# FFN up-projection by seven block products, weight sums on VectorE, down-projection in a stage of its own

## What was changed

The tokens are cut into two halves of 544 (512 prompt and 32 sample tokens, in chunks of 256 and 288 columns), and D into two halves of four blocks. A pair is gate tile i and value tile i. With the tile (gate or value) and the half of D, a pair's weights are a 2 by 2 block matrix, and so are the normed tokens by half of D and half of the tokens. Pairs 0 to 2 are made plainly, in eight block products (four outputs of eight blocks of D). Pairs 3 to 21 are made in seven block products by the Strassen-Winograd scheme: four sums of token blocks are made once, behind the first pairs, four sums of weight blocks are made on VectorE for each pair, and four outputs come from products that accumulate in PSUM, three snapshots of a running sum that ScalarE copies to SBUF, and three additions on VectorE. The convolution now works on a whole tile of 1090 columns.

The gated tiles go to DRAM. Behind the last pair the down product runs as a stage of its own, in thirds of three token tiles. It sums over all 22 blocks in PSUM and loads w_down once for each third, together with the tokens of g. x1 is stored to DRAM before the FFN, as its place holds token sums, and loaded back in the first third.

The diff is cut to its core; the removed rounds are those of the kernel above.

```diff
+        def weight_sums(dve, i, raw, w, lo_before):
+
+            dve.wait_ge(raw5_in[i % 2], 64 * (i // 2 + i % 2))
+            if w:
+                dve.wait_ge(lo_w, lo_before)
+            a11, a12, a21, a22 = raw[:, 0, 0:512], raw[:, 0, 512:D], raw[:, 1, 0:512], raw[:, 1, 512:D]
+            s2, s1, s3, s4 = (stemp[:, x, :] for x in range(4))
+            dve.tensor_tensor(s1, a21, a22, ALU.add).then_inc(s_done, 1)
+            dve.tensor_tensor(s3, a11, a21, ALU.subtract).then_inc(s_done, 1)
+            dve.wait_ge(s_done, 4 * w + 1)
+            dve.tensor_tensor(s2, s1, a11, ALU.subtract).then_inc(s_done, 1)
+            dve.wait_ge(s_done, 4 * w + 3)
+            dve.tensor_tensor(s4, a12, s2, ALU.subtract).then_inc(s_done, 1)
+
+        HI_OPS = [(0, 2, lambda raw: raw[:, 0, :]),
+                  (2, 2, lambda raw: stemp[:, 0:2, :].rearrange("p x n -> p (x n)")),
+                  (4, 1, lambda raw: stemp[:, 2, :]),
+                  (5, 1, lambda raw: raw[:, 1, 512:D]),
+                  (6, 1, lambda raw: stemp[:, 3, :])]
...
+        NF = FF // P
+        ORDER = [0, 1, 2, 3, 8, 4, 5, 6, 7]
+        LAST = NI - 1
...
+        FIRST7 = 3
+        NW = NF - FIRST7
+        COLS = [(0, 256), (256, 544)]
+        DB = (6, 7)
...
+        OPS = {name: at(f"ops_{name}", [P, 2, 4, 544], F32R, where) for name, where in
+               (("B11", zone), ("B21", zone + BLOCK), ("B12", zone + 2 * BLOCK), ("B22", zone + 3 * BLOCK), ("T3", zone + 4 * BLOCK),
+                ("T1", x1_at), ("T2", x1_at + BLOCK), ("T4", zone + 2 * BLOCK))}
...
+        raws = [wraw, wraw_odd]
...
+        def unit(w, u, n=1):
+            return w[:, u // 2, 512 * (u % 2):512 * (u % 2 + n)]
...
+        def full_product(pe, i, q, chunk):
+            x, h = (0, 0, 1, 1)[q], (0, 1, 1, 0)[q]
+            c0, c1_ = COLS[chunk]
+            out = psum[:, 2 * q + chunk, 0:c1_ - c0]
+            for k in range(KT):
+                b = OPS[("B11", "B12", "B21", "B22")[2 * (k // 4) + h]]
+                ws = slice(P * k, P * k + P)
+                for n, (w, y) in enumerate(((whi, 0), (whi, 1), (wlo, 0))):
+                    mm = pe.matmul(out, w[:, 2 * x, ws], b[:, y, k % 4, c0:c1_], start=(k == 0 and n == 0),
+                                   stop=(k == KT - 1 and n == 2))
+            return mm
...
+            @block.sync
+            def _(sp):
+                sp.dma_start(gain[:, :], a["norm2_g"][0:1, :].to_broadcast([P, D])).then_inc(s5["gain_in"], 16)
+                for pos, t in enumerate(ORDER):
+                    sp.wait_ge(dn4_ev, 18 * LAST + 2 * pos + 2)
+                    sp.dma_start(scr["x1"][t, 0:rows(t), :], x1[0:rows(t), t, :]).then_inc(x1_out, 16)
...
+            PRODUCTS = [("P1", 0, "B11", 0, 1), ("P2", 1, "B21", 1, 1), ("P6", 2, "T2", 0, 2), ("P5", 3, "T1", 2, 2),
+                        ("P7", 4, "T3", 0, 3), ("P4", 5, "T4", 0, 4), ("P3", 6, "B22", 2, 5)]
+            SUMS = [("T1", "B12", "B11"), ("T2", "B22", "T1"), ("T3", "B22", "B12"), ("T4", "B21", "T2")]
+
+            def region(i, b):
+                return (3 * (i - FIRST7) + b) % 4
...
+                def store_g(i):
+                    sp.wait_ge(g_done, i + 1)
+                    sp.dma_start(scr["g"][i, :, 0:SEQ], cvv[:, 0:SEQ]).then_inc(g_out, 16)
+                    sp.dma_start(scr["g"][i, :, SEQ:T], cvv[:, SEQ + 2:UPC - 2]).then_inc(g_out, 16)
+
+                def load_step(n):
+                    q, k = step_of(n)
+                    if n < 2:
+                        sp.wait_ge(lo_w, ops_before(NF - 2) + 4)
+                    else:
+                        sp.wait_ge(lo5, 2 * n - 2)
+                    rows_ = w_down[:, k, :]
+                    for h in range(2):
+                        sp.dma_start(wraw[:, n % 2, 512 * h:512 * h + 512], rows_[:, 512 * h:512 * h + 512]).then_inc(step_in[n % 2], 16)
+                    if n < 2:
...
+                    sp.wait_ge(g_out, 32 * (k + 1) if q == 0 else 32 * NF)
+                    sp.dma_start(graw[:, n % 2, 0:gcols(q)], scr["g"][k, :, 384 * q:384 * q + gcols(q)]).then_inc(step_in[n % 2], 16)
+
+                def load_back(t):
+                    if t == 0:
+                        sp.wait_ge(pr_done, products_before(NF))
+                        sp.dma_start(fgain[:, :], a["final_g"].rearrange("(a n) -> a n", a=1).to_broadcast([P, D])).then_inc(back_in, 16)
+                    if t < NT - 1:
+                        sp.dma_start(x1[:, t, :], scr["x1"][t]).then_inc(back_in, 16)
+                    else:
+                        sp.dma_start(x1s[0:DEC, :], scr["x1"][t, 0:DEC, :]).then_inc(back_in, 16)
...
+                load_pair(1)
+                for i in range(NF):
+                    if i:
+                        store_g(i - 1)
+                    if i + 2 < NF:
+                        load_pair(i + 2)
+                    elif i == NF - 2:
+                        load_step(0)
+                        load_step(1)
+                    else:
+                        load_step(2)
+                for n in range(3, 7):
+                    load_step(n)
+                store_g(NF - 1)
...
+                def weights_hi(i, n):
+                    u, wide, src = hi_op(i, n)
+                    act.wait_ge(raw5_in[i % 2], 64 * (i // 2 + i % 2))
+                    if i < FIRST7:
+                        act.wait_ge(pr_done, products_before(i - 1) + 2 + 2 * n)
+                    elif i == FIRST7:
+                        act.wait_ge(pr_done, products_before(i - 1) + (2, 2, 4, 4, 4)[n])
+                    else:
+                        act.wait_ge(pr_done, products_before(i - 1) + (2, 4, 5, 6, 7)[n])
+                    if i >= FIRST7 and n in (1, 2, 4):
+                        act.wait_ge(s_done, 4 * (i - FIRST7) + 4)
+                    act.activation(unit(whi, u, wide), src, ACT.Copy).then_inc(hi_w, 1)
...
+                def token_hi(n):
+                    act.wait_ge(t_sum, 3 * n + 3)
+                    act.activation(OPS[SUMS[n][0]][:, 0], tsum[:, :, :], ACT.Copy).then_inc(t_hi, 1)
+
+                def snapshot(i, x):
+                    w = i - FIRST7
+                    act.wait_ge(pr_done, products_before(i) + (1, 3, 5)[x])
+                    if w:
+                        act.wait_ge(cadd, 3 * (w - 1) + (1, 3, 2)[x])
+                    r = region(i, 0)
+                    act.activation(snap[x][:, :, :], psum[:, 2 * r:2 * r + 2, 0:288], ACT.Copy).then_inc(snap_ev, 1)
...
+                def c21(i):
+                    act.wait_ge(pr_done, products_before(i) + 6)
+                    act.wait_ge(cv_done, 2 * i)
+                    r = region(i, 0)
+                    act.activation(up_prompt(1, 0), prompt_of(r), ACT.Copy)
+                    act.activation(up_sample(1, 0), sample_of(r), ACT.Copy).then_inc(c21_ev, 1)
...
+                def step_hi(n):
+                    q, _ = step_of(n)
+                    act.wait_ge(step_in[n % 2], 48 * (n // 2 + 1))
+                    if n >= 5:
+                        act.wait_ge(dk_done, n - 4)
+                    else:
+                        act.wait_ge(pr_done, products_before(NF - 1) + (2, 4, 6, 7, 7)[n])
+                    if n in (3, 4):
+                        act.wait_ge(cadd, 3 * NW)
+                    act.activation(whi[:, n % 5, :], wraw[:, n % 2, :], ACT.Copy).then_inc(hi5, 1)
+                    if n >= 3:
+                        act.wait_ge(dk_done, n - 2)
+                    act.activation(gk[:, n % 3, 0:gcols(q)], graw[:, n % 2, 0:gcols(q)], ACT.Copy).then_inc(hi5, 1)
...
+                for i in range(FIRST7, NF):
+                    if i == FIRST7:
+                        full_evac(i - 1, 3)
+                        tails(i - 1)
+                        token_hi(i)
+                        weights_hi(i, 2)
+                        weights_hi(i, 3)
+                        weights_hi(i, 4)
+                    else:
+                        weights_hi(i, 3)
+                        weights_hi(i, 4)
+                        tails(i - 1)
+                    snapshot(i, 0)
+                    if i + 1 < NF:
+                        weights_hi(i + 1, 0)
+                    else:
+                        step_hi(0)
+                    if i > FIRST7:
+                        sigmoid(i - 1)
+                    snapshot(i, 1)
+                    state(i)
+                    if i == NF - 1:
+                        step_hi(1)
+                    snapshot(i, 2)
+                    if i + 1 < NF:
+                        weights_hi(i + 1, 1)
+                        weights_hi(i + 1, 2)
+                    else:
+                        step_hi(2)
+                    c21(i)
+                tails(NF - 1)
+                step_hi(3)
+                sigmoid(NF - 1)
+                step_hi(4)
+                act.wait_ge(ft_ready, 1)
...
+                def token_sum(n):
+                    name, one, other = SUMS[n]
```

(276 more changed lines are left out.)

692 lines of the change are left out of this document (278 added, 414 removed).

## The program it belongs to

```python
x = x + (jax.nn.sigmoid(g_attn) * a + jax.nn.sigmoid(g_conv) * c) @ w_out
up, new_ffn = causal_dwconv(rmsnorm(x, norm2_g) @ w_up, ffn_buf, ffn_dw_w, ffn_dw_b)
gate, val = jnp.split(up, 2, axis=-1)
x = x + (jax.nn.silu(gate) * val) @ w_down
...
y_prompt = rmsnorm(xp, final_g)
```

## The kernel as it stood

| What | Value |
|---|---|
| Median of three runs | 1676.21 us (1674.69 to 1677.56) |
| The profiled execution: time, span | 1679.71 us, 1677.9 us |
| TensorE busy | 1626.8 us (97%) |
| VectorE busy | 1150.2 us (69%) |
| ScalarE busy | 609.4 us (36%) |
| TensorE in 900 to 1640 us (FFN) | busy throughout, granted clock 1.00 |
| VectorE, ScalarE busy in 1200 to 1400 us | 135.00 us, 50.65 us of 200 |
| Chain that ended last, the up line (L1696) and the down line (L1463) | 31%, 13% |

### Its profile

The page is one execution under the profiler, slowest core; times in us unless marked ns, Lnnn a source line. Parts: engine busy times, 40 slices in busy tenths (PEclk is TensorE's granted clock), DMA queues, the critical chain, the costliest instruction groups (busy, mean ns, idle before and its releaser), DMA issues. The chain is left out here.

```text
span 1677.9 us, 26605 instructions
## 1 busy us (share of the span) xinstructions
PE 1626.8 (97%) x9742; PEld 1504.6 (90%) x9742; DVE 1150.2 (69%) x1657; ACT 609.4 (36%) x1541; POOL 104.4 (6%) x80
## 2 busy tenths in 40 slices
PE   7999999998999999999999999999999999999998
PEld 6988887887987999999989999999999999999996
DVE  5579799798797234455567676676766667676677
ACT  5546546446445244211144231312313123131224
POOL 0000000000000223333320000000000000000000
PEclk9999999999999999999999999999999999999999
DMA  6320310401322522633222110211102012020102
GB/s 192 86 76 20 96 58 20 128 26 38 105 78 84 173 88 92 229 104 103 80 62 74 40 51 26 63 38 50 50 25 63 25 50 63 25 63 15 60 13 109
DMA packets 145799, 119.16 MB, mean 71 GB/s; under 512 B 6747, under 2 KB 130111, under 8 KB 145720
## 3 DMA queue, kind: packets, MB, share of 16 engines
q1 hardware_dynamic: 145720, 118.09, 22.7%
HBM read 95.57 MB, written 22.50 MB: 70 GB/s over the span
## 5 line engine op out<-in xcount | busy, mean ns | idle before, releaser
L1696 PE MATMUL bank<-h2hi,whi 128*128 128x368 f32 (+1 forms) x1056 | 346.2, 328 | 2.3 <-PEq L1702 2.3
L1696 PE MATMUL bank<-h2hi,wlo 128*128 128x368 f32 (+1 forms) x1056 | 346.0, 328 | 0.0
L1696 PE MATMUL bank<-h2lo,whi 128*128 128x368 f32 (+1 forms) x1056 | 345.4, 327 | 0.0
L1473 DVE TENSOR_TENSOR x<-bank,x 128x512 f32<-128x512 f32 x240 | 160.5, 688 | 148.3 <-PE bank L1463 143.3
L1463 PE MATMUL bank<-whi,mlh 128*128 128x512 f32 x608 | 218.1, 390 | 2.2 <-PEq L1483 1.2
L1696 PEld LDWEIGHTS bank<-h2hi,whi 128*128 128x128 f32 x1056 | 198.7, 188 | 2.8 <-issue 2.4
L1696 PEld LDWEIGHTS bank<-h2lo,whi 128*128 128x128 f32 x1056 | 198.8, 188 | 0.4
L1696 PEld LDWEIGHTS bank<-h2hi,wlo 128*128 128x128 f32 x1056 | 198.7, 188 | 0.0
L837 DVE SCALAR_TENSOR_TENSOR c_sb<-u,dww,c_sb 128x1118 f32<-128x1118 f32 x120 | 165.8, 1382 | 2.6
L1463 PEld LDWEIGHTS bank<-whi,mlh 128*128 128x128 f32 x608 | 114.2, 188 | 26.1 <-issue 3.0
L1463 PE MATMUL bank<-w5hi,mlh 128*128 128x512 f32 x352 | 136.9, 389 | 0.0
(11 more groups left out here) (223 smaller groups left out, 3238.4 us busy)
## 6 DMA issues: line engine op xcount, KB each, us to landing
wraw<-in_w_up SPq DMA_DIRECT2D x88, 256.0 KB, 3.2
wraw<-in_w_in SPq DMA_DIRECT2D x30, 512.0 KB, 4.9
wraw<-in_w_down SPq DMA_DIRECT2D x44, 256.0 KB, 2.8
scr_gate<-gst SPq DMA_DIRECT2D x11, 544.0 KB, 4.5
gch<-scr_gate SPq DMA_DIRECT2D x16, 368.0 KB, 3.9
xt<-in_x_prompt SPq DMA_DIRECT2D x8, 512.0 KB, 5.1
kpast<-in_cache_sb_k SPq DMA_DIRECT2D x16, 256.0 KB, 5.4
wraw<-in_w_out SPq DMA_DIRECT2D x16, 256.0 KB, 2.8
```

The lines of the kernel that those rows point to most:

```text
L1473: dve.tensor_tensor(y, bank[banks[d % len(banks)]][:, :], y, ALU.add).then_inc(down_ev, 1)
L1696: mm = pe.matmul(bank[(3 * tau + c) % 4][:, 0:c1_ - c0], w[:, ws], x[:, k, c0:c1_], start=(k == 0 and n == 0), stop=(k == KT - 1 and n == 2))
```

## Forecast, written ahead of the run

TensorE was taken to bound the kernel where the change acts. The sum was 1676 - 49 + 1 + 17 + 3 + 3 + 4 = 1655 us, range 1634 to 1692, with a chance of 0.77 for faster.

## Measured

Faster: a run takes 0.77% less time than it did.

The kernel after the change took 1662.64 us, the median of four runs (1660.57 to 1666.08), against 1675.52 us before (four runs, 1674.69 to 1677.56). The ratio is 0.9923 with a 95% interval of 0.9903 to 0.9944: faster by 0.8%.

What follows compares the result with a forecast made beforehand.

Steps and rivals of the forecast that it cites:

- Products of 19 pairs: On TensorE, a pair takes 20.8 us in seven products instead of 23.4 us, which removes 49 us over 19 pairs.
- Wait in front of the sixth product, P4: TensorE waits 0.9 us a pair for the third snapshot's copy and the drain, 17 us in all.
- Three plain pairs: The three pairs made in eight products cost 0.4 us more each, 1 us in all.
- Token sums (first seven-product pair): An allowance of 3 us for the token sums at the start, as VectorE's work barely fits under TensorE's.
- Transitions: An allowance of 3 us for the two transitions, as VectorE's work barely fits under TensorE's.
- Down stage: An allowance of 4 us for x1 coming back among the loads and for shorter last steps; a step lasts 4.1 us.
- short passes run at the rate of the long ones: At 0.43 ns a column and 6 ns a pass, 256 columns take 0.117 us, 288 take 0.131, unless weight loads limit them.
- VectorE was forecast at 20 us a pair: VectorE's convolutions, gating, weight remainders, weight sums and block additions take 20 us, barely under TensorE's 21.7 with the wait.
- The feared other outcome: Loads pace the down stage at 5 us instead of 4.1 for 66 steps, losing 60 us, about 1711 us; slower: chance 0.19.

## Looking back

### Why the prediction was right, and where its sum was off

The main cause of the 12.9 us: 19 pairs of FFN tiles are made from 168 passes of 256 and 288 columns instead of 144 of 352 and 368, which saves 2.6 us a pair, 50 us in all. Against that, a wait of TensorE for a copy of a partial sum takes 1.1 us of each pair back, 21 us in all, and the plain pairs, the ways into and out of the seven-product pairs and the down stage take some 15 us more. With that copy and its wait left out the kernel took 1643.24 us instead of 1662.64; with 16 of the 19 pairs made plainly it took 1698.2 us, slower than the 1677.4 us of the kernel before beside it. So the seven products earn the whole gain, and the rest of the rearrangement (halves, widths, a down stage of its own) earns nothing by itself.

The forecast, 1655 us, was 8 us too fast. The sum in the two traces, from the last down product ahead of the FFN to the last matmul (a plain pair is one made in eight products; the transitions are the way into the pairs and from them into the down stage):

| Term | Predicted, us | Traces, us | From |
|---|---|---|---|
| Products of 19 pairs | -49 | -50.2 | 23.72 a pair before (1253.88 to 1301.31, two pairs, first row below), 21.08 in seven products of 3.01 |
| Wait in front of the sixth product, P4 | +17 | +20.7 | pair of 22.17 less 21.08 |
| Three plain pairs | +1 | +1.1 | 4 x 6.02 less 23.72 |
| Token sums (first seven-product pair) | +3 | +5.7 | wait 3.1, then 5.57 instead of 3.01 at half clock |
| Transitions | +3 | +7.8 | waits for weight remainders 2.2, switch 4.2 and 1.6 at half clock, start 1.5 (32.6 less 31.1, the stretch to the first pass of the pairs' stage without its up passes), less 1.7 of half clock that the old start had |
| Down stage | +4 | +0.6 | 261.6 from its first pass to the end of its last, less 11 x 23.58 and the 1.6 counted above |
| Sum | -21 | -14.3 | the spans give -14.0 behind the common part, the medians -12.9 |

```profile
1253.88 0.33 PE L1696 MATMUL bank<-h2hi,whi 128*128 128x368 f32 x1
```

- That short passes run at the rate of the long ones was extrapolated from 352 and 512 columns: 0.117 and 0.131 us forecast, 0.1175 and 0.133 measured. Weight loads, listed with 188 to 190 ns each, did not limit them: with the wait for the copy left out, a pass started every 117.5 or 133 ns all through the pairs. This step held to 1 us in 50.
- The wait was seen in the code before it ran: the sixth product (P4) accumulates onto what the fifth (P7) has just finished, and the running sum must be copied out in between. The copy was forecast at 0.65 us and took 0.651. The mis-sized part was the cost around it, not 0.9 but 1.09 us: 1.00 until P4 starts (0.33 from the start of P7's last pass to the copy, 0.65 for the copy, 0.15 from its end to P4, less the 0.13 of a pass), and 0.09 because P4's first passes start slowly, 3.10 us for the product instead of 3.01. The Trainium skill (PSUM — Partial Sum Buffer, section "The four PSUM rules") says that a synchronised read of a partial sum in the middle of an accumulation group is allowed. The trace agrees: it has 57 such copies, and behind each the next product adds to the same banks.
- VectorE was forecast at 20 us a pair, barely under TensorE. It was busy 83% of 22.17 us over 13 pairs, 18.4 us, and with TensorE's wait gone it still fitted into 21.09 us, busy 87%. The forecast added durations of rows, and operations start closer together than they last: the 13 pairs' durations add up to 19.5 us a pair. The other 0.5 us is the scaling, above all of the convolutions (7.1 us by their rows, not 7.5).
- The step that was off is the 6 us for the token sums and the two transitions: the traces show 13.5. VectorE makes token sums and token remainders beside the convolutions of three plain pairs, and is behind when the first seven-product pair wants its addition. Moving ScalarE's copy ahead there only turned a wait of 3.13 us for ScalarE into one of 3.30 us for VectorE. At the switch, the last output copy stood on ScalarE behind a wait for a load, 4.2 us; with that order changed the kernel took 1659.2 us. Both waits cost more than their length, 2.6 and 1.6 us, because the passes behind them ran at half clock for a time, and the forecast had counted no clock.
- The feared other outcome, a down stage paced by its loads at 5 us a step, did not come: TensorE was busy in all of it, at 4.1 us a step of 18 passes and 3.6 us a step of 16 in the last third, while up to 230 GB/s were moved, and of the 4 us allowed 0.6 were used, which hid part of the error above. It is closer than that looks, though. In the last third ScalarE's copies of the weights, nearly all of which waited for a load, came every 3.7 us (18 intervals from 1573.01 to 1638.99 us), no faster than TensorE's steps, so that a lead of steps made ahead seems to have kept TensorE busy. With the copy of the partial sum left out it showed one wait of 1.4 us for its tokens of g, and with 16 pairs made plainly, where those copies came every 3.9 us, one of 3.0 us.

What stays open: the runs after spread over 5.5 us, more than the 1.1 us between the traces' 14 and the medians' 12.9, and what makes that spread was not settled. Nor was a kernel tried in which another product stands between P7 and P4, or in which the token sums are made earlier.

### What to carry to other kernels

A scheme that saves passes by keeping running sums puts a chain into PSUM: count each place where the next product accumulates onto what must first be copied out, and look for another product to put between them. Two of the three copies here had one, and after the first seven-product pair TensorE never waited for them; the third had none and cost 1.1 us, 40% of what the scheme saved in a pair. On a saturated TensorE, look at the seams too, where another engine's in-order queue holds a short copy behind a long wait. The two waits at the seams here, 3.1 and 4.2 us, cost 2.6 and 1.6 us more in half-clock passes.

### What the runs showed of the hardware

Half clock (1.2 of 2.4 GHz) behind an idle TensorE was not a matter of the last gap alone. The rows give a window, its length, TensorE's busy time and passes, the granted clock, DMA share and GB/s: the kernel after at the first seven-product pair, the switch and ahead of the FFN, and last the kernel with three seven-product pairs ahead of the FFN.

```profile
968.00:972.00 4.00, 4.00 (x19) 0.50 0.00 0
1390.00:1392.00 2.00, 2.00 (x6) 0.50 0.32 113
856.00:860.00 4.00, 4.00 (x23) 1.00 0.42 174
856.00:860.00 4.00, 4.00 (x17) 0.57 0.29 121
```

After 3.13 us idle the next 24 passes took 5.57 us instead of 3.01, and after 4.21 us the first ten passes of 512 columns took 3.9 us instead of 2.3. But 0.83 us idle in every 22 us never lowered the clock. At the start of the FFN the kernel before fell to half behind 2.30 us idle, while the kernel after did not behind 2.40 us: its first 24 passes took 2.93 us, 2.8 being normal. And behind the same wait ahead of the FFN, 1.96 and 1.99 us, the clock stayed at full in the kernel after and fell in the one with three seven-product pairs. What decides it was not settled.

VectorE's operations of 512 columns are listed with 0.69 us each, and start 0.60 us apart (947.15, 947.75 and 948.36 us in the trace after). Over 13 seven-product pairs VectorE's durations add up to 19.5 us a pair and its busy time to 18.4, so the sum overstates it by 6%.
